# Neighbourhood attention rebuilt: both heads' scores on row halves, the bias as a factor, projections between the units

### What does this kernel compute?

```python
def one_row(args):
    q_row, r, rs = args
    k_band = lax.dynamic_slice_in_dim(kg, rs, wr, axis=2)
    v_band = lax.dynamic_slice_in_dim(vg, rs, wr, axis=2)
    k_win = k_band[:, :, :, col_idx, :]
    v_win = v_band[:, :, :, col_idx, :]
    logits = jnp.einsum('bhqd,bhrqcd->bhqrc', q_row, k_win).astype(jnp.float32) * scale
    dr = rs + jnp.arange(wr) - r + (NA_WIN_ROWS - 1)
    bias = rpb[:, dr[None, :, None], dc[:, None, :]]
    logits = logits + bias.astype(jnp.float32)[None]
    p = jax.nn.softmax(logits.reshape(b, h, GRID_W, wr * wc), axis=-1)
    p = p.reshape(b, h, GRID_W, wr, wc).astype(v.dtype)
    return jnp.einsum('bhqrc,bhrqcd->bhqd', p, v_win)
```

### What does the change do?

The two heads of a pair now lie in the two halves of the partitions of q and k, and each score product reads 64 of the 128 rows. The bias products are gone: ScalarE takes the exponential of the bias table in place (8 pieces of 672 columns a head pair), and VectorE multiplies the exponentials of the scores with it. ScalarE takes each head's exponentials in one instruction of 640 (or 512) columns. A third of a head pair's next q, k or v (512 tokens of one of them) is projected in between the scores of one query tile and the values of the tile before, in 36 of the 64 units, and VectorE takes all projections out of PSUM; they and the turned outputs share two banks. The scores of both heads share two PSUM pairs, which hold one query tile at a time. Tables and q, k, v have two buffers.

```diff
+    nq = [rv(49152 + i * 8192, 4096, BF16) for i in range(2)]
+    nk = [rv(53248 + i * 8192, 4096, BF16) for i in range(2)]
+    notok = [rv(65536 + i * 256, 256, BF16) for i in range(8)]
+    nw = [rv(67712 + i * 2048, 2048, BF16, "p (k n) -> p k n", k=KD) for i in range(3)]
+    nE = [[rv(73856 + i * 2560 + hh * 1280, 1280, BF16) for hh in range(2)] for i in range(2)]
+    nv = [rv(80000 + i * 4224, 4160, BF16, "p (t h c) -> p t h c", t=NT, h=2) for i in range(2)]
+    nb = [rv(88448 + i * 10752, 10752, BF16) for i in range(2)]
+    nbt = [b.rearrange("p (h v q) -> p h v q", h=2, v=21) for b in nb]
-    nabt = rv(XO, 10752, BF16, "p (h v q) -> p h v q", h=2, v=21)
...
+        NAJ = {("p", 0, i): i for i in range(12)}
+        NAT = {}
+        for i in range(64):
+            hp, t = i // 16, i % 16
+            if t % 4 != 1 and hp < 3:
+                NAT[i] = ("p", hp + 1, t - (t + 2) // 4)
+            elif t % 4 == 1 and i > 1:
+                NAT[i] = ("T", (i - 5) // 4, 0)
+            if i in NAT:
+                NAJ[NAT[i]] = len(NAJ)
+        NAJ["T", 15, 0] = len(NAJ)
+        def window(i):
+            kts = na_key_tiles(i % 16)
+            return kts[0][0], kts[0][1], len(kts)
+        def load_na_w(e, hp):
             for i, c0 in enumerate((O_NQ, O_NK, O_NV)):
...
+                if hp:
+                    e.wait_ge(sm["a_job"], NAJ["p", hp - 1, 4 * i + 3] + 1)
+                e.dma_start(out=nw[i], in_=kpn(win_d[:, c0 + hp * 128:c0 + (hp + 1) * 128])).then_inc(sm[f"a_w{i}"], 16)
+        def load_na_bias(e, hp):
+            if hp >= 2:
+                e.wait_ge(sm["a_mul"], 32 * (hp - 1))
+            e.dma_start(out=nbt[hp % 2], in_=nab_d[2 * hp:2 * hp + 2].rearrange("h v k q -> k h v q")
+                        ).then_inc(sm["nab"], 16)
+        def pe_na(e):
+            def bank(job):
+                return bk((7, 2)[job % 2])
+            def project(hp, p, job):
+                w, n = p // 4, p % 4
+                if n == 0:
+                    e.wait_ge(sm[f"a_w{w}"], 16 * (hp + 1))
+                if job >= 2:
+                    e.wait_ge(sm["a_free"], job - 1)
+                if w < 2:
                     for k in range(KD):
-                        ins = e.matmul(bk(6 + n % 2), lhsT=wsl[li % 2][w][:, k, :], rhs=hT[:, k, n * 512:(n + 1) * 512],
+                        ins = e.matmul(bank(job), lhsT=nw[w][:, k, :], rhs=hT[:, k, n * 512:(n + 1) * 512],
                                        start=(k == 0), stop=(k == KD - 1))
...
                 else:
...
+                    for tt in range(4):
+                        t = 4 * n + tt
+                        for k in range(KD):
+                            ins = e.matmul(bank(job)[:, tt * 128:(tt + 1) * 128], lhsT=hT[:, k, t * 128:(t + 1) * 128],
+                                           rhs=nw[2][:, k, :], start=(k == 0), stop=(k == KD - 1))
+                ins.then_inc(sm["a_job"], 1)
+            def turned(g, job):
+                e.wait_ge(sm["a_free"], job - 1)
+                e.wait_ge(sm["a_on"], 4 * g + 4)
+                for j in range(4):
+                    ins = e.transpose(out=bank(job).bitcast(BF16)[:, j * 128:(j + 1) * 128], in_=notok[4 * (g % 2) + j],
+                                      identity=identb[:])
+                ins.then_inc(sm["a_job"], 1)
+            def scores(i):
+                hp, t = i // 16, i % 16
+                kt0, _, w = window(i)
+                if t == 0:
+                    e.wait_ge(sm["a_free"], NAJ["p", hp, 7] + 1)
+                if i:
+                    e.wait_ge(sm["a_exp"], 2 * i)
+                for c in range(w):
+                    kt = kt0 + c
+                    for hh in range(2):
+                        r = slice(64 * hh, 64 * hh + 64)
+                        ins = e.matmul(pairs[hh][:, c * 128:(c + 1) * 128], lhsT=nk[hp % 2][r, kt * 128:(kt + 1) * 128],
+                                       rhs=nq[hp % 2][r, t * 128:(t + 1) * 128], start=True, stop=True)
+                ins.then_inc(sm["a_s"], 1)
+            def values(i):
+                hp = i // 16
+                kt0, _, w = window(i)
+                if i >= 2:
+                    e.wait_ge(sm["a_on"], i - 1)
+                if i % 16 == 0:
+                    e.wait_ge(sm["a_free"], NAJ["p", hp, 11] + 1)
+                    e.wait_ge(sm["a_one"], 2)
+                for hh in range(2):
+                    for c in range(w):
+                        ins = e.matmul(bk(i % 2)[:, hh * 65:(hh + 1) * 65], lhsT=nE[i % 2][hh][:, c * 128:(c + 1) * 128],
+                                       rhs=nv[hp % 2][:, kt0 + c, hh, :], start=(hh == 0 and c == 0), stop=(c == w - 1),
                                        skip_group_check=True)
...
+                        if c == 0:
+                            ins._wait_ge(sm["a_mul"], 2 * i + hh + 1)
+                ins.then_inc(sm["a_pv"], 1)
+            for p in range(12):
+                project(0, p, p)
+            scores(0)
+            for i in range(64):
+                if i < 63:
+                    scores(i + 1)
+                if i in NAT:
+                    kind, a, p = NAT[i]
+                    if kind == "p":
+                        project(a, p, NAJ[NAT[i]])
+                    else:
+                        turned(a, NAJ[NAT[i]])
+                values(i)
+            turned(15, NAJ["T", 15, 0])
         def act_na(e):
...
+            def bias(hp, c0, c1):
+                if c0 == 0:
+                    e.wait_ge(sm["nab"], 16 * (hp + 1))
+                e.activation(out=nb[hp % 2][:, c0:c1], in_=nb[hp % 2][:, c0:c1], func=AF.Exp).then_inc(sm["a_bias"], 1)
+            for c in range(8):
+                bias(0, 672 * c, 672 * c + 672)
+            for i in range(64):
+                w = window(i)[2]
+                for hh in range(2):
+                    if hh == 0:
+                        e.wait_ge(sm["a_s"], i + 1)
+                    e.activation(out=nE[i % 2][hh][:, 0:128 * w], in_=pairs[hh][:, 0:128 * w], func=AF.Exp
+                                 ).then_inc(sm["a_exp"], 1)
+                if i < 48 and i % 16 >= 8:
+                    c = i % 16 - 8
+                    bias(i // 16 + 1, 672 * c, 672 * c + 672)
         def dve_na(e):
...
+            def bank(job):
+                return bk((7, 2)[job % 2])
+            def free(kind, hp, p):
+                job = NAJ[kind, hp, p]
+                if kind == "T":
+                    e.tensor_copy(out=oT[:, hp // 4, (hp % 4) * 512:(hp % 4 + 1) * 512],
+                                  in_=bank(job).bitcast(BF16)[:, 0:512]
+                                  )._wait_ge(sm["a_job"], job + 1).then_inc(sm["a_free"], 1)
+                elif p < 4:
+                    e.tensor_scalar(out=nq[hp % 2][:, p * 512:(p + 1) * 512], in0=bank(job), scalar1=0.125, scalar2=None,
+                                    op0=ALU.mult)._wait_ge(sm["a_job"], job + 1).then_inc(sm["a_free"], 1)
+                elif p < 8:
+                    e.tensor_copy(out=nk[hp % 2][:, (p - 4) * 512:(p - 3) * 512], in_=bank(job)
+                                  )._wait_ge(sm["a_job"], job + 1).then_inc(sm["a_free"], 1)
+                else:
+                    g = p - 8
+                    e.tensor_copy(out=nv[hp % 2][:, 4 * g:4 * g + 4, :, 0:64],
+                                  in_=bank(job).rearrange("p (t h c) -> p t h c", t=4, h=2)
+                                  )._wait_ge(sm["a_job"], job + 1).then_inc(sm["a_free"], 1)
+            def weighted(i, hh):
+                hp = i // 16
+                _, v0, w = window(i)
+                if i % 16 == 0 and hh == 0:
+                    e.wait_ge(sm["a_bias"], 8 * (hp + 1))
+                E = nE[i % 2][hh][:, 0:128 * w]
+                e.tensor_tensor(out=E, in0=E, in1=nbt[hp % 2][:, hh, v0:v0 + w, :].rearrange("p v q -> p (v q)"), op=ALU.mult
+                                )._wait_ge(sm["a_exp"], 2 * i + hh + 1).then_inc(sm["a_mul"], 1)
+            def normed(i):
+                o2 = bk(i % 2)[:, 0:130].rearrange("p (h c) -> p h c", h=2)
+                rc = stat[:, 44 + 2 * (i % 2):46 + 2 * (i % 2)]
+                if i >= 2:
+                    e.wait_ge(sm["a_on"], i - 1)
+                e.reciprocal(out=rc, in_=o2[:, :, 64])._wait_ge(sm["a_pv"], i + 1).then_inc(sm["a_rc"], 1)
+                if i >= 8:
+                    e.wait_ge(sm["a_job"], NAJ["T", i // 4 - 2, 0] + 1)
+                e.tensor_tensor(out=notok[i % 8].rearrange("p (h c) -> p h c", h=2), in0=o2[:, :, 0:64],
+                                in1=rc.unsqueeze(2).to_broadcast([128, 2, 64]), op=ALU.mult
+                                )._wait_ge(sm["a_rc"], i + 1).then_inc(sm["a_on"], 1)
+            for b in range(2):
+                e.memset(nv[b][:, :, :, 64:65], 1.0).then_inc(sm["a_one"], 1)
+            for p in range(12):
+                free("p", 0, p)
+            for i in range(65):
+                if i < 64:
```

(55 more changed lines are left out.)

### Where does the old version spend its time?

How to read it: one execution, slowest core, us unless ns; L and a number is a source line. 1 busy time by engine, 2 the same in 40 slices (tenths; PEclk the granted TensorE clock), 3 DMA queues, 4 the chain that set the end, 5 groups by cost and what they waited for, 6 DMA issues and landing times.

```text
span 2068.3 us, 31393 instructions; the slowest of 8 cores (2055.6 to 2068.3 us)
## 1 busy us (share of the span) xinstructions
PE 1861.0 (90%) x12509; PEld 998.2 (48%) x12704; DVE 751.6 (36%) x1291; ACT 763.0 (37%) x1196; POOL 129.3 (6%) x157
## 2 busy tenths in 40 slices
PE   4999999999669889887979999986969999999998
PEld 2444344445334367663456666653425444344443
DVE  1343523327222211113555445433525233513327
ACT  4611010217332255552237777773226101011115
POOL 1010000000101000001110000000110010000000
PEclk9999999999769999998999999998989999999999
DMA  9261415031603214425311010002471161314004
GB/s 203 77 82 14 59 21 72 8 34 22 58 0 27 20 17 44 44 29 47 31 21 17 2 17 2 1 1 23 39 96 26 22 82 14 58 21 72 1 1 163
DMA packets 148923, 82.01 MB, mean 40 GB/s; under 512 B 90224, under 2 KB 137616, under 8 KB 148784
## 3 DMA queue, kind: packets, MB, share of 16 engines
q0 software_dynamic: 143760, 61.42, 26.4%
q1 hardware_dynamic: 5024, 18.58, 2.6%
HBM read 133.00 MB, written 8.39 MB: 68 GB/s over the span
## 4 chain that ended last, share of the span: by engine, by line
PE 85%; DVE 5%; DMA 4%; ACT 3%; issue 3%; POOL 0%; DVEq 0%; ACTq 0%; POOLq 0%
PE P L405 15%; PE B L377 14%; PE P L663 8%; PE P L386 7%; PE B L386 7%; PE B L942 5%; PE B L657 4%; PE P L925 3%; DMA R<-ffn_w_up 2%; PE P L746 2%; PE P L748 2%; PE P L1135 1%; PE P L708 1%; PE B L762 1%; PE B L708 1%
## 5 line engine op out<-in xcount | busy, mean ns | idle before, releaser
L418 ACT ACTIVATE R<-B 128x512 f32<-128x512 f32 x176 | 105.0, 597 | 697.0 <-PE B L377 696.9
L377 PE MATMUL B<-hT,R 128*128 128x512 bf16 x1377 | 334.4, 383 | 13.7 <-DMA R<-ffn_w_up 9.8
L405 PE MATMUL P<-R 128*128 128x512 bf16 x1379 | 310.6, 379 | 2.9 <-issue 0.5
L1016 ACT ACTIVATE R<-P 128x1024 bf16<-128x1024 f32 x256 | 257.4, 1022 | 111.3 <-PE P L925 57.7
L377 PEld LDWEIGHTS B<-hT,R 128*128 128x128 bf16 x1408 | 137.6, 98 | 180.4 <-issue 19.4
L451 DVE SCALAR_TENSOR_TENSOR xs<-P,xs 128x512 f32<-128x512 f32 x256 | 176.9, 691 | 112.8 <-PE P L405 112.2
L405 PEld LDWEIGHTS P<-R 128*128 128x128 bf16 x1408 | 131.7, 97 | 175.9 <-issue 29.0
L942 PE MATMUL B<-R 128*128 128x129 bf16 x2048 | 163.2, 220 | 24.3 <-DVE R L1051 14.9
L663 PE MATMUL P<-hT,R 128*128 128x512 bf16 x756 | 184.4, 386 | 0.6
L942 PEld LDWEIGHTS B<-R 128*128 128x128 bf16 x2048 | 127.8, 97 | 85.4 <-issue 37.0
L386 PE MATMUL B<-hT,R 128*128 128x512 bf16 x691 | 166.8, 382 | 0.7
(11 more groups left out here) (179 smaller groups left out, 1940.5 us busy)
## 6 DMA issues: line engine op xcount, KB each, us to landing
R<-ffn_w_gate POOLq DMA_DIRECT2D x22, 512.0 KB, 9.1
R<-ffn_w_up POOLq DMA_DIRECT2D x22, 512.0 KB, 12.0
R<-ffn_w_down POOLq DMA_DIRECT2D x6, 1536.0 KB, 18.4
y<-R SPq DMA_DIRECT2D x16, 512.0 KB, 2.7
R<-w_in POOLq DMA_DIRECT2D x28, 256.0 KB, 7.0
xs<-x SPq DMA_DIRECT2D x3, 2048.0 KB, 16.8
R<-w_gate POOLq DMA_DIRECT2D x24, 256.0 KB, 5.5
R<-nab POOLq DMA_DIRECT2D x4, 1344.0 KB, 15.0
```

What stands on the lines that cost most here:

```text
L377: ins = e.matmul(pg, lhsT=wgs[s][sl][:, k, cc * 128:(cc + 1) * 128], rhs=hT[:, k, n * 512:(n + 1) * 512], start=(k == 0), stop=(k == KD - 1))
L405: ins = e.matmul(bk(4 + d % 2), lhsT=actT[:, c, t * 128:(t + 1) * 128], rhs=wds[gi % 2][:, c, j * 512:(j + 1) * 512], start=(c == 0), stop ...
L418: e.activation(out=sgs[u % 2], in_=bk(u % 2), func=AF.Silu)._wait_ge(sm[f"f{s}_gate"], u + 1).then_inc(sm[f"f{s}_silu"], 1)
L1016: e.activation(out=dE[U % 2], in_=pairs[U % 2][:, :], func=AF.Exp, bias=-SLOPES[blk // 4] * 512.0 * abs(kt // 4 - blk % 4))._wait_ge(sm["d ...
```

### What were the times without the change?

| what | before |
|---|---|
| median of 3 runs | 2072.29 us |
| the profiled execution's own time | 2069.88 us |
| its span on the slowest core (core 0) | 2068.3 us |
| spans of the 8 cores | 2055.6 to 2068.3 us |
| TensorE busy, share of the span | 1861.0 us, 90% |
| VectorE busy | 751.6 us, 36% |
| ScalarE busy | 763.0 us, 37% |
| bias products of neighbourhood attention, first and last start | 739.2 and 936.3 us |

### What did the forecast say?

TensorE was to bound 36 units with a projection (2.7 us), the loop of scores and exponentials the other 28 (2.15 us): 157 us against 197, minus 40, with the start minus 46, giving 2026 us, range 2000 to 2050.

### Did it help?

The kernel now needs 2.9% less time.

The kernel after takes 2011.35 us against 2072.12 us before; the ratio is 0.9709, with a 95% interval of 0.9687 to 0.9731. That is 61 us, or 2.9%, less. The profiled execution took 2012.14 us, with a span of 2010.5 us on its slowest core (core 1).

What follows compares the result with a forecast made beforehand.

Steps and rivals of the forecast that it cites:

- faster by over 2%: Whole kernel: the outcome given chance 0.57, against 0.38 for within 2% and 0.05 for slower.
- The mechanism: Units with a projection between query tiles: TensorE sets their length, with waits 2.7 us.
- The removed bias products: Score products on TensorE: 608 bias products go, at 54 ns each about 33 us.
- The units: The 64 query tiles: 36 with a projection at 2.7 us, 28 without at 2.15, 157 us against 197.
- The start: Start of the stage: the 6.4 us wait for the zeroed halves goes, taking the gain from 40 to 46 us.
- VectorE's product: Exponentials times table on VectorE: 0.83 us each at most, less if 16-bit operands run faster.
- the forecast's case inside 2%: Filled units: at 0.83 us a VectorE product they take 3.0 us, gain about 30 us; within 2% had 0.38.
- The low clock: TensorE, idle at exponentials, gets the low clock through the units: products cost double, about 2130 us; slower had 0.05.
- ScalarE's exponential: Each head's 640-column exponential in a unit: estimated 0.70 us by slope, 1.41 us for both heads.

### Why was the prediction right?

The prediction was 2026 us (2000 to 2050), faster by over 2% as the likeliest case. The time was 2011.35 us, within the range and 15 us below the middle. The mechanism held: with projections put between the query tiles, TensorE alone sets the length of those units. That the total came so near is in part luck, as two of the terms below show.

**The main cause** of the 61 us is that the projections run while ScalarE and VectorE work on the exponentials. Before, TensorE did a pair's projections in a block of about 22 us (775.7 to 797.9 for the second pair), and ScalarE, which took some of them out of PSUM, had no exponentials of scores to take from 773.4 to 798.6 us (timeline of the kernel before):

```profile
772.79 0.60 ACT L802 ACTIVATE R<-P 128x512 bf16<-128x512 f32 x1 [0.34 <-PE P L748]
...
798.62 1.08 ACT L802 ACTIVATE R<-P 128x512 bf16<-128x512 f32 x2 [8.24 <-PE P L748]
```

After, 36 of the 64 units (a unit is one query tile of both heads) hold the projection of 512 tokens of one of q, k, v, and such a filled unit takes 2.52 us against 1.93 to 2.25 us without. With the projections put back into blocks alone, and all else of the change kept, the kernel took 2061.87 us: 50 us of the 61 came back, 52.5 us by the length of the rebuilt stage in its trace. Part of that is the clock. In that run the granted clock fell to 0.50 in each stretch of units without projections, where a unit takes 2.25 us instead of 1.93; at 0.32 us in some 39 more units at the low clock, that is an estimated 12 us, which leaves about 40 us for the overlap itself.

**The removed bias products** were listed with 33 us among what goes, though the forecast's sum went by the units' lengths. What they are worth depends on what else bounds the units. Left out of the kernel before by themselves, they brought about 10 us (2059.11 us), since the tiles then ran into ScalarE's exponentials, busy 17.58 us of 20. Put back into the changed kernel, all ten of a unit in one group, they cost 39 us (2050.72 us), since there TensorE is the chain: 0.57 us in a filled unit and, at the low clock, 1.19 us in a unit of the last head pair. The gains overlap: 50 for the filling, 39 for the bias and 7 for scoring on half the rows (2018.24 us with the scores over all 128 rows) sum to more than 61, so they don't add up: each is worth what it is only with the others in place.

**The units** were predicted at 36 x 2.7 + 28 x 2.15 = 157 us. They took 148.4 us (first scores at 730.5, last value product at 878.9). The filled ones took 2.52 us, 91 us in all, and the others come out at (148.4 - 91) / 28 = 2.05 us. In a filled one the projection takes 1.83 us in the chain, the values 0.30 and the scores 0.39: projection and values together are near the forecast's 1.72 and 0.5, the scores lie within its 0.3 to 0.54, and the waits allowed for beside them were not there. That the others came near 2.15 is partly luck: they are 1.93 us at the high clock, with both exponentials in 1.31 us and not 1.41, and 2.25 us at the low clock of the last head pair, which the forecast's sum had not counted.

**The start** was predicted to give 6 us, the wait for the zeroed halves of q. From the stage's start to the first scores there were 31.2 us before (708.1 to 739.3) and 22.7 us after (707.8 to 730.5), 8.5 us less. But the wait fell only from 6.4 to 1.7 us, by 4.7: the two zeroings on its path took 1.76 and 1.78 us of it, and some wait stays without them. The other 3.8 us weren't forecast: the projections behind the wait took 24.8 us before, with a granted clock of 0.83 in the mean of 700 to 720 us, and 21.0 us after, with 1.00.

These two terms, 49.7 us in the units instead of 40 and 8.5 instead of 6 at the start, are 12 of the 15 us between forecast and result; the rest lies outside the stage, which gave 58.2 of the 60.8 us.

**VectorE's product** of the exponentials with the table had been bounded by 0.83 us, and the forecast's case inside 2% hung on it. It took 0.49 us, so VectorE needs 1.09 (two products) + 0.17 + 0.29 (the division) + 0.68 (a projection out of PSUM) = 2.2 us in a filled unit of 2.52 and isn't the bound. The Trainium skill, page "VectorE: DVE Perf Modes", section on the perf-mode tier table, gives a product of two bf16 tensors in SBUF the 2x mode, and of two fp32 tensors 1x; the measured 492 ns against the 0.83 us extrapolated from the slower rows agrees with it. One sum of the forecast was off here: units of 3.0 us instead of 2.7 take 36 x 0.3 = 11 us from its 46, which leaves 35 us and not about 30, still inside 2%.

**The low clock** was named as the strongest way to a slower end, at 2130 us if it held through all units. It came, at 0.50, but only in the last head pair, where there is no projection to fill in. There a unit takes 2.25 us instead of 1.93, 5 us over 16 units.

**ScalarE's exponential** of 640 columns was put at 0.70 us by slope and took 0.701.

### What carries over to other kernels?

Where one engine waits for another in a serial loop (scores, exponentials, scores again), put independent work of the waiting engine inside the loop: here 66 us of projections (36 x 1.83) cost 0.3 to 0.6 us in each of 36 units (2.52 against 2.25 or 1.93), and the granted clock stayed at 1.00 there besides. What a removed instruction is worth can be asked only of the new order: the same bias products were worth about 10 us in the old order and 39 us in the new one. Group products by the rows that they use: with the bias products put back into the changed kernel, alternating 64-row and 128-row products cost 69 us more than the same products in two groups (2119.21 against 2050.72 us), an estimated 50 of them by the changes themselves.

### What did the runs show that was not expected?

Each change between 64-row and 128-row products costs TensorE about 0.1 us: two half-row products of the two heads run side by side and follow the two before them at 0.06 us, two full-row products at 0.11 us, but a full-row pair starts 0.16 us after a half-row pair and the next half-row pair 0.22 us after it. So half rows saved 0.17 us in the scores of a unit (0.56 to 0.39 us), gave 0.10 back at the change from the values, and were worth 7 us in the whole kernel (9.5 us by the stage in the trace).

The granted clock follows what fills the units: 1.00 with projections between them, 0.50 soon after they end (0.74 in the mean of 840 to 860 us, 0.50 from 860 to 880 us), and with the projections in blocks 0.50 in most of each stretch of units and about 1.00 late in the blocks.
